# A hybrid decoder layer on 8 cores: the mixed stage with three gate banks, a bank for the small attention, squares of the decay by Exp, and other choices of whole and split weight blocks

## The diff under test

- No z job is split any more, so the copies of the local activations in high, low and bfloat16 parts go too. The z jobs come in another order.
- Out blocks 3 to 6 are split (before: 3 to 7). Of the up blocks, 15 of those from 3 on are whole, most at other places than the 12 before.
- The gate tiles use three banks in turn (before: two), and the sigmoids are interleaved with an evacuation of q.
- The small attention tile has a bank, buffers and semaphores of its own, and two products for its values instead of four.
- The square of the decay comes from a second Exp on ScalarE; before, VectorE multiplied the decay by itself.
- The scaled prompt rows for k and v are made by ScalarE (before VectorE), the own rows of the recurrence's input are evacuated by ScalarE (before VectorE), the constants of the decay are made by GpSimd. The squares of group A are taken by ScalarE from PSUM.
- `MIX_ORDER` and the lists of ScalarE and VectorE are in a new order; `h2` and `xg` change places.

```diff
-Z_JOBS = ("k", "q0", "q1", "v", "q2", "q3", "lg0", "lg1", "sc0", "su0", "sb0", "sc1", "su1", "sb1")
+Z_JOBS = ("q1", "k", "q0", "v", "q3", "q2", "sc0", "lg0", "su0", "lg1", "sb0", "sc1", "su1", "sb1")
...
-OUT_SPLIT = tuple(range(3, KD))
+OUT_SPLIT = (3, 4, 5, 6)
 UNSCALED = 3
-UNSPLIT_LATE = (38, 42)
-UP_SPLIT = tuple(j for j in range(UNSCALED, NU) if j % 4 != 1 and j not in UNSPLIT_LATE)
-Z_SPLIT = ("q2", "q3", "lg0", "lg1")
-HL_HIGHS = 6
-SPLIT_UNITS = tuple(LX + Z_JOBS.index(j) for j in Z_SPLIT) + tuple(OUT_U0 + m for m in OUT_SPLIT) + tuple(UP_U0 + j for j in UP_SPLIT) + tuple(DOWN_U0 + d for d in DOWN_ORDER)
+UP_WHOLE = (3, 6, 8, 10, 14, 18, 22, 23, 30, 31, 33, 39, 40, 42, 43)
+UP_SPLIT = tuple(j for j in range(UNSCALED, NU) if j not in UP_WHOLE)
+SPLIT_UNITS = tuple(OUT_U0 + m for m in OUT_SPLIT) + tuple(UP_U0 + j for j in UP_SPLIT) + tuple(DOWN_U0 + d for d in DOWN_ORDER)
...
-Z_BLOCK = {"k": 0, "v": 1, **{f"q{c}": 2 + c for c in range(4)}}
-
-READ_BY = {j: ("A" if j not in Z_SPLIT and (j[:2] in ("lg", "sc") or j[0] == "q") else "V") for j in Z_JOBS}
-
-MIX_ORDER = ("k", "q0", "q1", "gate0", "gate1", "both_s1", "v", "t1", "vt", "t2", "q2", "q3", "both_pv1", "both_s3", "lg0",
-             "lg1", "sc0", "t3", "su0", "s5", "t4", "sb0", "both_pv3", "sc1", "t5", "su1", "pv5", "sumA", "sb1",
-             "sumB")
+Z_BLOCKS = ("k", "v", "q0", "q1", "q2", "q3", "lg0", "lg1", "sc0", "su0", "sb0", "sc1", "su1", "sb1")
+
+READ_BY = {j: ("A" if j[:2] in ("lg", "sc") or j[0] == "q" else "V") for j in Z_JOBS}
+
+MIX_ORDER = ("q1", "k", "q0", "gate00", "gate01", "both_s1", "gate10", "gate11", "v", "q3", "t1", "t2", "vt", "q2", "sc0", "both_s3",
+             "small_s", "lg0", "su0", "lg1", "both_pv1", "small_t", "t3", "sb0", "sc1", "t4", "su1", "small_pv", "both_pv3", "sumA",
+             "sumB", "sb1")
 EARLY_OUT = (0, 2, 1)
 OUT_BANKS = (0, 1, 2, 6, 7)
-ATT_BANK = {0: 6, 1: 7, 2: 6, 3: 7, 4: 6, 5: 7}
+GATE_BANKS = (3, 4, 5)
+ATT_BANK = {1: 7, 2: 6, 3: 7, 4: 6}
+SMALL_BANK = 4
...
-        h2 = hl[:, :, 0:SW]
-        xg = mrg
+        h2 = mrg
+        xg = hl[:, :, 0:SW]
...
+            for k in range(KD):
+                ins = nc.scalar.activation(hk[:, k, :], xp[:, k, PRE - KPRE:], ACT.Copy, scale=gain_mix[:, k:k + 1])
+            ins.then_inc(hk_ready, 1)
...
+            def own_evac(c):
+                act.wait_ge(lx_done, 2 * LX + c + 1)
+                nc.scalar.activation(x_pad[c][:, 3 + PRE:3 + SEQ], bank[4 + c][:, 0:BACK + OWN], ACT.Copy)
+                nc.scalar.activation(x_pad[c][:, SEQ + 6:SEQ + 7], bank[4 + c][:, LOC - 2:LOC - 1], ACT.Copy).then_inc(own_read, 1)
...
-            def sigmoids(c):
-                for w in range(2):
-                    for t, (lo, hi) in enumerate(GATE_TILES):
-                        n = (2 * c + w) * NGT + t
-                        act.wait_ge(gates_done, n + 1)
-                        nc.scalar.activation((r_a, i_g)[w][c][:, lo:hi], bank[3 + n % 2][:, 0:hi - lo], ACT.Sigmoid,
-                                             bias=place[("lru_ba", "lru_bi")[w]][:, c:c + 1]).then_inc(gates_read, 1)
+            def sigmoids(c, w):
+                for t, (lo, hi) in enumerate(GATE_TILES):
+                    n = (2 * c + w) * NGT + t
+                    act.wait_ge(gates_done, n + 1)
+                    nc.scalar.activation((r_a, i_g)[w][c][:, lo:hi], bank[GATE_BANKS[n % len(GATE_BANKS)]][:, 0:hi - lo], ACT.Sigmoid,
+                                         bias=place[("lru_ba", "lru_bi")[w]][:, c:c + 1]).then_inc(gates_read, 1)
 
             def decay(c):
 
-                act.wait_ge(c8_ready, 1)
+                act.wait_ge(c8_ready, 2)
                 act.wait_ge(gates_read, (2 * c + 1) * NGT)
-                nc.scalar.activation(th[c], r_a[c], ACT.Tanh, scale=c8[:, c:c + 1]).then_inc(tanh_done, 1)
+                nc.scalar.activation(th[c], r_a[c], ACT.Tanh, scale=c8[:, c:c + 1])
+                nc.scalar.activation(hb[c], r_a[c], ACT.Exp, scale=neg_2c8[:, c:c + 1]).then_inc(tanh_done, 1)
                 act.wait_ge(tanh_done, c + 1)
...
+            own_evac(0)
+            own_evac(1)
             lru_first_tap(0)
+            q_evac(1)
             lru_first_tap(1)
-            hl_copies()
-            unit_high(to_split(-3)[0])
+            sigmoids(0, 0)
             q_evac(0)
-            unit_high(to_split(-3)[1])
-            unit_high(to_split(-3)[2])
-            q_evac(1)
-            unit_high(to_split(-3)[3])
-            sigmoids(0)
-            sigmoids(1)
+            sigmoids(0, 1)
+            sigmoids(1, 0)
+            sigmoids(1, 1)
             exps(1)
             exps(2)
             decay(0)
+            probs_t_copy(1)
+            q_evac(3)
+            probs_t_copy(2)
             v_tokens()
-            split_half("q2", q_sb[:, 2, :])
-            probs_t_copy(1)
-            probs_t_copy(2)
-            split_half("q3", q_sb[:, 3, :])
+            q_evac(2)
+            split_out(0)
             decay(1)
+            sc_evac(0)
             exps(3)
-            split_half("lg0", lg[:, 0, :])
+            lg_evac(0)
             exps(4)
-            lg_square(0)
-            split_half("lg1", lg[:, 1, :])
+            small_exp()
+            root(0)
+            root(1)
+            lg_evac(1)
             probs_t_copy(3)
-            sc_evac(0)
-            root(0)
-            lg_square(1)
-            root(1)
+            gelu_tanh()
+            nc.scalar.preload_act_table_set(LN_EXP)
+            small_t_copy()
+            small_evac()
             probs_t_copy(4)
-            gelu_tanh()
-            exps(5)
-            nc.scalar.preload_act_table_set(LN_EXP)
-            split_out(0)
+            sc_evac(1)
             split_out(1)
-            probs_t_copy(5)
-            sc_evac(1)
+            split_out(2)
+            att_square()
             att_evac()
-            square("A")
+            square("B")
             group_rstd("A")
-            split_out(2)
-            square("B")
             group_rstd("B")
...
-            V.tensor_tensor(hk[:, :, :], xp[:, :, PRE - KPRE:], gain_mix.unsqueeze(2).broadcast_to([P, KD, KPRE]), ALU.mult).then_inc(hk_ready, 1)
...
             def lru_m(c):
-                dve.wait_ge(decay_ready, c + 1)
-                link(V.tensor_tensor(hb[c], r_a[c], r_a[c], ALU.mult))
+                dve.wait_ge(tanh_done, c + 1)
                 V.scalar_tensor_tensor(out=th[c], in0=hb[c], scalar=1.0, in1=th[c], op0=ALU.add, op1=ALU.mult).then_inc(m_ready, 1)
...
+            def small_max():
+                dve.wait_ge(small_scored, 1)
+                link(V.tensor_tensor_reduce(small_probs[:, :], bank[SMALL_BANK][:, 0:WIN + HALO], place["mask_small"], SCALE,
+                                            place["sink_small"], ALU.add, ALU.max, maxes[2][:, 0:1]))
+                link(V.tensor_scalar(neg_max[2][:, 0:1], maxes[2][:, 0:1], -1.0, None, ALU.mult))
+                V.tensor_tensor(sink_exp[2][:, 0:1], place["sink_small"], neg_max[2][:, 0:1], ALU.add).then_inc(small_maxed, 1)
...
-            for t in range(2):
-                for c in range(LX):
-                    lx_evac(t, c)
-            for c in range(LX):
-                lx_evac(2, c)
-            lru_constants()
+            lx_evac(0, 0)
+            lx_evac(0, 1)
+            lx_evac(1, 0)
+            lx_evac(1, 1)
             lru_conv(0)
+            lru_conv(1)
             kv_evac("k", k_sb)
-            lru_conv(1)
-            hl_to_low()
-            for u in to_split(-3)[:2]:
-                unit_low(u)
-            lru_ix(0)
-            unit_low(to_split(-3)[2])
             score_max(1)
             score_max(2)
             rescale(1)
             kv_evac("v", v_sb)
             rescale(2)
-            unit_low(to_split(-3)[3])
-            z_add("q2", q_sb[:, 2, :])
+            lru_ix(0)
+            lru_m(0)
             lru_ix(1)
-            z_add("q3", q_sb[:, 3, :])
-            lru_m(0)
             score_max(3)
             score_max(4)
-            z_add("lg0", lg[:, 0, :])
+            lru_m(1)
+            small_max()
             rescale(3)
-            lru_m(1)
-            z_add("lg1", lg[:, 1, :])
+            small_rescale()
             rescale(4)
+            su_evac(0)
             gelu_argument()
-            score_max(5)
             lru_scan(0)
-            rescale(5)
-            su_evac(0)
-            sb_evac(0)
             lru_scan(1)
             gelu_twice()
+            sb_evac(0)
             lru_out(0)
             lru_out(1)
-
+            su_evac(1)
             scale_group("A")
-            su_evac(1)
             scale_group("B")
             sb_evac(1)
             split_heads("AB")
...
-            V.tensor_tensor(h2, xg[:, :, :], rstd_l[:, 0:SW].unsqueeze(1).broadcast_to([P, KD, SW]), ALU.mult).then_inc(h2_ready, 1)
+            V.tensor_tensor(h2[:, :, :], xg, rstd_l[:, 0:SW].unsqueeze(1).broadcast_to([P, KD, SW]), ALU.mult).then_inc(h2_ready, 1)
...
```

(141 more changed lines are left out.)

141 lines of the change are left out of this document (57 added, 84 removed).

## The computation

```python
def decoder_layer(x, ...):
    h = rmsnorm(x, g_mix)
    z = h @ w_in                                   # 1024 -> 2048
    q, k, v, lru_x, lru_g, sc_b, sc_c, sc_u = jnp.split(z, cuts, axis=-1)
    a_out, k_new, v_new = attn_prompt(q, k, v, sinks)      # window 128, or attn_sample
    xc, lru_buf_new = causal_conv(lru_buf, lru_x, lru_conv_w)       # width 4
    hseq, h_last = rglru(xc + lru_conv_b, h0, ...)
    b_out = hseq * jax.nn.gelu(lru_g)
    sc_conv, sc_buf_new = causal_conv(sc_buf, sc_c * sc_u, sc_conv_w)   # width 3
    c_out = sc_b * sc_conv
    merged = concatenate([rmsnorm(a_out, ..), rmsnorm(b_out, ..), rmsnorm(c_out, ..)])
    x = x + merged @ w_out                         # 1024 -> 1024
    up = rmsnorm(x, g_ffn) @ w_up                  # 1024 -> 5632
    upc, ffn_buf_new = causal_conv(ffn_buf, up, ffn_conv_w)
    u, gt = jnp.split(upc, 2, axis=-1)
    return x + (jax.nn.silu(gt) * u) @ w_down      # 2816 -> 1024; a final rmsnorm follows

def rglru(xc, h0, wa, ba, wi, bi, lam):
    r = sigmoid(xc @ blockdiag(wa) + ba); i = sigmoid(xc @ blockdiag(wi) + bi)
    log_a = -8.0 * r * softplus(-lam)
    a = exp(log_a)
    bx = sqrt(-expm1(2.0 * log_a)) * (i * xc)
    # h[t] = a[t] * h[t-1] + bx[t]
```

## Baseline

| | |
|---|---|
| median of 3 runs | 224.77 us (223.98 to 225.1) |
| the profiled execution: time / span of its slowest core | 222.31 / 220.2 us |
| spans of the 8 cores | 217.0 to 220.2 us |
| busy: TensorE / VectorE / ScalarE / GpSimd | 92% / 84% / 73% / 21% |
| DMA: moved, mean rate | 53.20 MB, 242 GB/s |
| chain that ended last | TensorE 65%, VectorE 14%, DMA 9%, ScalarE 8%, issue 3% |

### Its profile

One profiled execution on the slowest core, in us unless ns is written; L12 is line 12 of the kernel. 1 busy time (PEld: TensorE's weight loads), 2 busy tenths in 40 slices (PEclk: granted clock), 3 DMA queues, 4 the chain that ended last, 5 costly groups with the idle time before them and its releaser, 6 DMA issues.

```text
span 220.2 us, 4672 instructions; the slowest of 8 cores (217.0 to 220.2 us)
## 1 busy us (share of the span) xinstructions
PE 202.3 (92%) x1724; PEld 185.5 (84%) x1724; DVE 184.9 (84%) x368; ACT 161.7 (73%) x341; POOL 46.1 (21%) x84
## 2 busy tenths in 40 slices
PE   6799999899999977899989999999999997999980
PEld 6499989747879866799988999999999996999970
DVE  0699998994699888899979999899987989999812
ACT  3799969868868956738498888878867896997000
POOL 3000840000050000000004211121211230059960
PEclk9999999999999999999999999999999999699995
DMA  7999999993268741267999999999999999694002
GB/s 176 275 317 313 344 282 361 295 333 116 95 199 238 231 130 71 91 185 151 150 290 307 328 330 356 333 348 342 318 276 320 336 335 336 237 284 135 0 3 97
DMA packets 16854, 53.20 MB, mean 242 GB/s; under 512 B 2976, under 2 KB 3744, under 8 KB 16832
## 3 DMA queue, kind: packets, MB, share of 16 engines
q1 hardware_dynamic: 16544, 52.70, 76.5%
q10 hardware_dynamic: 288, 0.20, 0.3%
HBM read 52.13 MB, written 0.90 MB: 241 GB/s over the span
## 4 chain that ended last, share of the span: by engine, by line
PE 65%; DVE 14%; DMA 9%; ACT 8%; issue 3%; SPq 0%; DVEq 0%; ACTq 0%
PE psum L1509 10%; PE psum L1271 8%; PE psum L1531 8%; PE psum L1258 8%; PE psum L1517 6%; DMA late_slots<-in_w_down 6%; PE psum L1513 5%; PE psum L1536 4%; DMA region_a<-in_xp 3%; DVE late_slots_low L974 3%; PE psum L1450 2%; PE psum L1339 2%; ACT highs L718 2%; PE psum L1316 2%; PE psum L1461 2%
## 5 line engine op out<-in xcount | busy, mean ns | idle before, releaser
L974 DVE TENSOR_TENSOR late_slots_low<-late_slots,highs 128x1024 bf16<-128x1024 f32 (+1 forms) x35 | 42.4, 1217 | 0.0
L718 ACT ACTIVATE highs<-late_slots 128x1024 fp32r<-128x1024 f32 (+1 forms) x35 | 35.5, 1036 | 3.0 <-DMA late_slots<-in_w_down 1.6
L1509 PE MATMUL psum<-h_high_low,highs 128*128 128x264 f32 x232 | 35.4, 295 | 1.4 <-DVE early_slots_low L974 1.3
L1509 PEld LDWEIGHTS psum<-h_high_low,highs 128*128 128x128 f32 x232 | 30.0, 189 | 2.0 <-issue 1.9
L974 DVE TENSOR_TENSOR early_slots_low<-early_slots,highs 128x1024 bf16<-128x1024 f32 (+1 forms) x27 | 31.4, 1192 | 0.0
L1531 PE MATMUL psum<-y_high_low,highs 128*128 128x260 f32 x176 | 28.7, 304 | 1.6 <-DVE y_high_low L1215 1.6
L718 ACT ACTIVATE highs<-early_slots 128x1024 fp32r<-128x1024 f32 (+1 forms) x27 | 27.1, 1032 | 1.0 <-DMA early_slots<-in_w_down 0.9
L1531 PEld LDWEIGHTS psum<-y_high_low,highs 128*128 128x128 f32 x176 | 23.8, 199 | 2.0 <-DVE y_high_low L1215 2.0
L501 POOL TENSOR_TENSOR region_a<-region_a 128x129 f32<-128x129 f32 x20 | 9.6, 480 | 72.6 <-ACT region_a L823 72.6
L876 DVE SCALAR_TENSOR_TENSOR xp_lo<-region_a,const,xp_hi 128x892 fp32r<-128x892 f32 (+1 forms) x10 | 9.4, 958 | 7.3 <-ACT xp_hi L547 7.3
L1184 DVE SCALAR_TENSOR_TENSOR region_a<-psum,const,region_a 128x128 f32<-128x128 f32 x44 | 13.3, 343 | 1.2 <-ACT region_a L819 1.2
(11 more groups left out here) (233 smaller groups left out, 450.8 us busy)
## 6 DMA issues: line engine op xcount, KB each, us to landing
early_slots<-in_w SPq DMA_DIRECT2D x35, 512.0 KB, 12.3
late_slots<-in_w SPq DMA_DIRECT2D x33, 512.0 KB, 12.1
late_slots<-in_w_down SPq DMA_DIRECT2D x9, 448.0 KB, 10.4
region_a<-in_xp SPq DMA_DIRECT2D x8, 446.0 KB, 10.5
early_slots<-in_w_down SPq DMA_DIRECT2D x7, 448.0 KB, 11.2
late_slots<-in_w_down SPq DMA_DIRECT2D x6, 512.0 KB, 11.3
early_slots<-in_w_down SPq DMA_DIRECT2D x2, 512.0 KB, 11.2
xl<-in_xl SPq DMA_DIRECT2D x1, 536.0 KB, 12.6
```

The source lines that it names most:

```text
L718: nc.scalar.activation(high(u), slot(u)[:, 0:unit_len(u)], ACT.Copy).then_inc(high_ready, 1)
L974: V.tensor_tensor(low(u), slot(u)[:, 0:unit_len(u)], high(u).bitcast(F32), ALU.subtract).then_inc(low_ready, 1)
L1509: mm(ps[:, 0:2 * SW], high(u)[:, k * P:(k + 1) * P], h2_hl[:, k, :, :].rearrange("p h t -> p (h t)"), start=(k == 0), stop=False)
```

## Timing with the edit

The kernel now needs 4.5% more time.

The changed kernel takes 234.54 us (median of 4 runs, 232.61 to 235.2), beside 224.8 us before (223.98 to 225.1): 1.045 times the time before, 95% interval 1.040 to 1.050. It is slower by about 10 us. All ratios in this text leave out executions in which one die is over 1% longer than the other or the time is over 1.5% above the best of the same kernel, while medians keep all. The profiled execution took 234.59 us and its slowest core spans 232.8 us.

A forecast was written before the change was run, and what follows sets the result against it. TensorE was taken to set the pace from about 40 to 91 us, with short losses to in-order engines; -2.2 - 2.8 + 1.4 + 0.3 + 1.0 - 0.3 = -2.6 us from 224.8 gave 222.2 us, range 218.5 to 225.3 us.

The forecast's parts named there:

- The step that failed: Out and up stages: a whole block costs TensorE 1.85 us, a split one 1.51; three more up blocks whole, +1.0 us.
- The gates: Mixed stage, twelve gate tiles: at ScalarE's pace with three banks, 6.6 us instead of 8.8, a gain of 2.2 us.
- The idle time of 3.6 us before the out blocks: TensorE idle 1.2 us in 70:80 and 2.4 us in 80:90; less VectorE work and earlier scans gain 2.8 us.
- +1.4 us for four whole projection blocks: Mixed stage, TensorE: each whole projection block costs 0.34 us more than a split one, 1.4 us for four.
- the forecast for the mixed stage: Mixed stage: gates -2.2 us, idle time -2.8 us, four whole projection blocks +1.4 us.
- The whole out and up blocks, +1.0 us net: Out and up stages: one out block +0.3 us, three more up blocks +1.0, fewer splits giving back about 0.3.
- The path named for the slower side: Mixed stage: ScalarE's new order makes convolution and gates 2 us later, about 227 us; slower by over 0.5%: chance 0.13.

## Looking back

### Why the prediction was wrong

The forecast was 222.2 us with a range of 218.5 to 225.3 us, and a chance of 0.13 for slower; measured were 234.5 us.

**The main cause is TensorE's clock.** From about 91 to 93.5 us on, all eight cores were granted 0.81 of full speed to the end of the matmuls, where the kernel before had 1.00 but for short dips. Up and down stage together took 13.5 us more (83.8 + 38.5 us instead of 73.8 + 35.0), against a mixed stage that was 2.3 us shorter. On another chip, where the unchanged program kept its full clock, the same two stages took 73.1 + 37.7 us, which leaves 11.5 of the 13.5 us to the clock. With the changed mixed stage and the old blocks, four cores that were spared in two executions took 216.6 us on average and the twelve others 228.7 us: 12.1 us for the clock alone. And in its four executions on that other chip the unchanged program took 220.07 us, 0.981 times the kernel before (0.972 to 0.990).

**The step that failed** is the one that priced the stages behind the mixed stage: the up blocks were taken at 1.85 us whole and 1.51 us split, as in the trace before, and only the number of whole blocks was counted. They took 2.23 and 1.64 to 1.71 us. From these times 18 whole and 26 split up blocks make an estimated 10 to 12 us more, and the up stage was 10.0 us longer than before. The prediction named no path by which a denser mixed stage could change the clock of what follows.

**Which part sets it off.** On one chip the rebuilt mixed stage with the old blocks had the low clock (232.07 us, 1.036 times before), while the old mixed stage with the new blocks did not (225.13 us, 1.000 times before). The low clock also came before the first up block. So on that chip it is the mixed stage that makes the low clock the rule; with the old one and the new blocks nine executions of ten were free of it, and all thirteen of the kernel before there, while in the tenth one pair of cores had a low clock (means of 0.887 and 0.880). Which property of the mixed stage does it is open. With the gates on two banks the clock held, but so did that of the changed kernel beside it, on a chip that did not show the effect. A wait put into TensorE's list as a pause met exponentials that were already done and made no pause, so that run tests nothing. That TensorE is busier is not enough to tell the cases apart: of 30 to 80 us it was busy 47.95 us on a core that then fell to 0.81, and 48.25 us on a core of the kernel before, run on two cores of the same chip, that kept 1.00. What sets the chips apart is open as well, and so is whether it is the chip or its condition at the time. That the chip of the measured result behaves like the one where the mixed stage was exchanged is an inference from the same pattern: 0.81 from about 92 us.

**The gates, a gain of 2.2 us from a third bank and a freer ScalarE: right.** The two stretches of six gate tiles took 3.62 + 3.72 us in the changed kernel, 7.3 us, where the twelve tiles had lasted from 41.63 to 51.19 us, 9.6 us. Both times are 0.7 to 0.8 us above those forecast (6.6 and 8.8), the difference is as forecast. With the third bank taken away the two stretches took 8.8 us, so 1.5 us go to the bank and 0.8 us to what else changed there. The kernel then took 222.08 us instead of 220.07 on the same chip, 2.0 us more.

**The idle time of 3.6 us before the out blocks, of which 2.8 were to be gained, and +1.4 us for four whole projection blocks: the net gain was set too high.** The idle time did not all go, part of it moved: core 7 of the changed kernel is idle for 2.0 us between 80 and 84 us, waiting for ScalarE's copy of the attention's probabilities and for its squares, and the half clock behind it stretches the group sums: twelve matmuls take 3.01 us. With gates, idle time and blocks the forecast for the mixed stage was a gain of 3.6 us; the first out block came 2.3 us earlier. Whole projection blocks alone, in the old order, gave 0.997 times the time before (0.994 to 1.000), so they did not cost the kernel 1.4 us. That this was made up for by what ScalarE and VectorE no longer had to do is likely, but not shown.

**The whole out and up blocks, +1.0 us net: not settled.** Alone, with the old mixed stage, they gave 1.000 times before (0.995 to 1.006), an interval that holds both nothing and 1.0 us. The up stage does not run on TensorE alone everywhere: at full clock TensorE of core 7 of the changed kernel idled 1.9 us between 130 and 180 us with the DMA engines busy for 0.99 of the time, while core 0 idled 0.4 us in the whole stage. And that stage took 73.1 us there, beside 73.8 in the profiled execution of the kernel before.

**The path named for the slower side** was that ScalarE would scale the rows for k and v too early and delay the gates by 2 us. The first gate tile of the changed kernel started at 42.4 us as the median of the cores at full clock and at 42.6 us in the measured result, where it was 42.1 us before. It did not happen; what made the kernel slower was something else.

Taken together, at full clock the change is worth 5.4 us by the medians (225.44 - 220.07), and 2.3 to 6.3 us by the interval of the ratio. That is probably more than the 2.6 us forecast, and 220.07 us lies in the forecast range.

The Trainium skill, page "TensorE: Matmul & The Clock Gate", Part 1, describes a peak-current limiter that brings a die to 13/16 of the clock, 0.8125, once three of its cores run dense matmuls, and holds it while the load lasts. The level and the holding agree with the 0.81 of this case. The condition does not: with only cores 0 and 1 running, in one execution, the changed kernel had 0.81 from 92 us on (means of 0.867 and 0.862), and in other runs single pairs of a die were spared while the other pair of it was at the low clock. Here the measurement decides.

### What to carry to other kernels

When TensorE is made denser, the clock of all that follows is part of the forecast: give a chance and a price to a lower level (here 12 us of 217), and look at the granted clock by stretch before any other row when a result is off. A verdict of a few per cent on one chip can be the chip's: run the kernel itself beside each variant, on the same chip, before an experiment is taken to explain it. The run with two gate banks seemed to settle the cause until the unchanged kernel ran beside it and kept its clock too. And look in the trace whether an edit did what it was made for: the wait that was to make a pause of 1.4 us made none, as TensorE was busy 8.00 of the 8.00 us around it.

### What the hardware showed that was not expected

- A third level of the clock, 0.81, that comes within about 1 us on a core and holds for 130 us or more, on one chip with the new mixed stage in every execution on most of the cores (232.07 us with the old blocks), on another chip in none of the changed kernel's four executions (220.07 us).
- It comes and stays away by pairs of neighbouring cores: cores 2 and 3 at 216.1 and 214.1 us with 0.972 and 0.985, cores 4 and 5 at 217.4 and 218.6 us in another execution, all others at 226 to 230 us. With the old mixed stage and the new blocks a low clock came in one of ten executions, to cores 6 and 7 alone (232.5 and 233.2 us, 0.887 and 0.880).
- It came without load on the other six cores: 233.2 us on cores 0 and 1 alone, where the kernel before took 226.09 us (one execution each).
